# The last layer's feed-forward output map as seven block products instead of eight

**Trace summary.** How to read it: one execution, slowest core, us unless ns; L and a number is a source line. 1 busy time by engine, 2 the same in 40 slices (tenths; PEclk the granted TensorE clock), 3 DMA queues, 4 the chain that set the end, 5 groups by cost and what they waited for, 6 DMA issues and landing times. The chain is left out here.

```text
span 2161.7 us, 35591 instructions
## 1 busy us (share of the span) xinstructions
PE 2109.6 (98%) x14809; PEld 1990.9 (92%) x14809; DVE 1369.6 (63%) x2200; ACT 803.9 (37%) x1228; POOL 233.4 (11%) x124
## 2 busy tenths in 40 slices
PE   8999999999999999999999999999999999999997
PEld 7988887888998999999989988888899899999997
DVE  5765655665448777777767275566644684857575
ACT  4223444443326333233332244444433442423242
POOL 0000000000002142314100000000000030514140
PEclk9999999999999999999999999999999999999999
DMA  6742321112341332322446233111134122232222
GB/s 257 282 170 82 127 82 41 58 50 74 108 167 59 118 119 80 126 92 105 150 160 222 73 119 114 55 50 50 50 110 159 69 74 84 78 98 71 76 84 74
DMA packets 75056, 227.86 MB, mean 105 GB/s; under 512 B 7440, under 2 KB 15248, under 8 KB 74768
## 3 DMA queue, kind: packets, MB, share of 16 engines
q1 hardware_dynamic: 74896, 225.59, 30.3%
HBM read 217.57 MB, written 6.55 MB: 104 GB/s over the span
## 5 line engine op out<-in xcount | busy, mean ns | idle before, releaser
L866 PE MATMUL ps<-H,wr 128*128 128x320 f32 x4128 | 660.2, 314 | 6.2 <-ACT tmp L1572 3.6
L866 PEld LDWEIGHTS ps<-H,wr 128*128 128x128 f32 x4128 | 610.2, 189 | 32.0 <-issue 22.7
L979 PE MATMUL ps<-HF,slot 128*128 128x320 f32 x3360 | 495.2, 309 | 0.2
L979 PEld LDWEIGHTS ps<-HF,slot 128*128 128x128 f32 x3360 | 493.0, 188 | 1.2 <-DVE two L1953 0.8
L1052 PE MATMUL ps<-G,short 128*128 128x320 f32 x2112 | 311.8, 309 | 0.0
L1052 PEld LDWEIGHTS ps<-G,short 128*128 128x128 f32 x2112 | 310.1, 188 | 0.8 <-issue 0.8
L1832 POOL TENSOR_TENSOR ws<-ws 128x1024 f32<-128x1024 f32 x40 | 102.3, 2559 | 1822.3 <-DMA ws<-wff 1577.7
L1929 DVE TENSOR_TENSOR slot<-ws,slot 128x1024 fp32r<-128x1024 f32 (+1 forms) x160 | 222.4, 1393 | 31.7 <-ACT slot L1479 30.4
L1479 ACT ACTIVATE slot<-ws 128x1024 fp32r<-128x1024 f32 (+1 forms) x160 | 151.2, 950 | 237.5 <-PE ps L979 134.3
L2038 DVE SCALAR_TENSOR_TENSOR x<-ps,mod,x 128x128 f32<-128x128 f32 (+2 forms) x240 | 90.6, 433 | 145.1 <-PE ps L1052 102.2
L1903 DVE TENSOR_TENSOR wr<-wst,wr 128x1280 fp32r<-128x1280 f32 (+2 forms) x96 | 138.3, 1442 | 69.2 <-ACT wr L1436 69.0
(11 more groups left out here) (196 smaller groups left out, 2272.5 us busy)
## 6 DMA issues: line engine op xcount, KB each, us to landing
ws<-wff SPq DMA_DIRECT2D x88, 512.0 KB, 4.3
wst<-wgu SPq DMA_DIRECT2D x64, 640.0 KB, 3.9
sm<-adb SPq DMA_DIRECT2D x20, 1024.0 KB, 6.9
wst<-win SPq DMA_DIRECT2D x24, 512.0 KB, 5.0
ws<-wfa SPq DMA_DIRECT2D x32, 384.0 KB, 3.3
bt<-bias SPq DMA_DIRECT2D x32, 320.0 KB, 3.4
ws<-wfb SPq DMA_DIRECT2D x32, 320.0 KB, 3.1
adae<-adb SPq DMA_DIRECT2D x8, 1024.0 KB, 15.3
```

The source lines that it names most:

```text
L866: mm = pe.matmul(out[:, h, 0:TH], w[wi], act[:, ai, k, h * TH:(h + 1) * TH], start=first and i == 0, stop=last and i == 2)
L979: mm = pe.matmul(product_bank(n), slot[w][:, wi, at_:at_ + P], HF[:, form, ai, k, :], start=k == 0 and i == 0, stop=k == HK - 1 and i == 2)
```

**Starting point.**

| what | value |
| --- | --- |
| measured, median of three | 2164.32 us (2162.86 to 2167.41) |
| the profiled execution | 2163.51 us, span 2161.7 us |
| mean granted TensorE clock in it | 0.991 |
| TensorE busy | 2109.6 us (98% of the span), 14809 matmuls |
| VectorE busy | 1369.6 us (63%) |
| ScalarE busy | 803.9 us (37%) |
| GpSimd busy | 233.4 us (11%), 124 instructions |

**Reference program.**

```python
D_MODEL, DEPTH = 1024, 2
D_FF = ((-(-8 * D_MODEL // 3)) + 255) // 256 * 256      # 2816: 22 tiles of 128

    x = x + g1 * (jnp.sum(gates * up, axis=2) @ w_o)
    h2 = rmsnorm(x, norm2_g) * (1.0 + sc2) + sh2
    a, b = jnp.split(h2 @ w_ffn_in, 2, axis=-1)
    return x + g2 * ((jax.nn.silu(a) * b) @ w_ffn_out)
...
y_prompt = rmsnorm(xp, final_norm_g)
y_sample = rmsnorm(xs, final_norm_g)
```

**Modification.** In the second layer alone, the output map of the feed-forward goes by the same seven block products as the hidden tiles. A block is half of a group's hidden tiles by one of two chunks by half of the tokens, so one item makes two chunks, and a group has four items. The groups become 6, 6, 4 and 6 tiles (an even number each), in both layers. Each hidden tile is no longer stored as a high and a low part, but its halves are turned, two tiles at a time, into the seven forms that the products take: three block sums by GpSimd (`tile_sums`), high parts by ScalarE (`tile_hi`), low parts by VectorE (`form_low`). For the output map's weights GpSimd makes the block sums (`item_first`, `item_rest`) and the low halves of two of the four operands (`item_low`); VectorE makes the other two. The products are put together by VectorE and added to x from SBUF.

In the places ahead of a norm (the last chunk of the map before the feed-forward in both layers, and of the first layer's output map) the two halves of the tokens are computed one behind the other, and residual and square are done by halves. The load of the last modulation weights moves from the SyncE queue to ScalarE's, and the second layer's output weights come in two transfers per chunk. Left out below: the copies of the low-half helpers (`item_hi`, `item_lo`, `item_w`, `item_u3`), the loads, the squares, and declarations.

```diff
-GROUPS = (6, 6, 5, 5)
+GROUPS = (6, 6, 4, 6)
...
+def last_items():
+    items = []
+    for g, tiles in enumerate(GROUPS):
+        for i in fast_pairs(g):
+            items.append(Item(FAST * (L - 1) + len(items), g, i, False, i % 2, KD * P // 2))
+        for j in range(KD // 2):
+            items.append(Item(FAST * (L - 1) + len(items), g, j, True, j % 2, tiles // 2 * P))
+    return items
...
+D11, D21, D22, D_T1, D_T2, D_T3, D_T4 = range(7)
+D_MADE = {D11: 1, D_T1: 2, D21: 3, D22: 3, D_T3: 4, D_T2: 5, D_T4: 6}
...
+            def out_seventh(it, n, w, q, f, kk):
+                tiles = GROUPS[it.g] // 2
+                for k in kk:
+                    for i, (wi, ai) in enumerate(((0, 0), (0, 1), (1, 0))):
+                        at_ = q * HW + k * P
+                        mm = pe.matmul(product_bank(n), slot[w][:, wi, at_:at_ + P], tile_form(f, ai, k),
+                                       start=k == 0 and i == 0, stop=k == tiles - 1 and i == 2)
+                if kk[-1] == tiles - 1:
+                    mm.then_inc(prod[n], 1)
+            def out_pair(it):
+                n, tiles = it.n, GROUPS[it.g] // 2
+                ready = 6 * (G0[it.g + 1] // 2 - 1)
+                every, early_, late_ = range(tiles), range(tiles - 1), range(tiles - 1, tiles)
+                def made(f):
+                    if it.i == 0:
+                        pe.wait_ge(d_lo, ready + D_MADE[f])
+                pe.wait_ge(f_lo[GA], n + 1)
+                pe.wait_ge(p1_copied, n)
+                made(D11)
+                out_seventh(it, 1, GA, 0, D11, every)
+                if it.i == 0:
+                    pe.wait_ge(u3_made, n)
+                    made(D_T1)
+                    out_seventh(it, 5, GA, 1, D_T1, every)
+                pe.wait_ge(f_lo[GC], n + 1)
+                pe.wait_ge(c21_made, n)
+                if it.i:
+                    out_seventh(it, 2, GC, 1, D21, every)
+                else:
+                    out_seventh(it, 2, GC, 1, D21, early_)
+                pe.wait_ge(f_lo[GB], n + 1)
+                pe.wait_ge(c12_made, n)
+                if it.i:
+                    out_seventh(it, 6, GB, 0, D_T2, every)
+                    pe.wait_ge(u3_made, n)
+                    out_seventh(it, 5, GA, 1, D_T1, every)
+                    out_seventh(it, 7, GC, 0, D_T3, every)
+                else:
+                    out_seventh(it, 6, GB, 0, D_T2, early_)
+                    out_seventh(it, 7, GC, 0, D_T3, early_)
+                    made(D21)
+                    out_seventh(it, 2, GC, 1, D21, late_)
+                    made(D_T3)
+                    out_seventh(it, 7, GC, 0, D_T3, late_)
+                    made(D_T2)
+                    out_seventh(it, 6, GB, 0, D_T2, late_)
+                pe.wait_ge(u2_made, n + 1)
+                out_seventh(it, 3, GB, 1, D22, every)
+                pe.wait_ge(f_lo[G3], n + 1)
+                made(D_T4)
+                out_seventh(it, 4, G3, 0, D_T4, every)
...
+                def halves_in_turn(c):
+                    w = short[OUT_SLOT[c % 3]][n]
+                    for h in range(2):
+                        for k in range(n):
+                            for i, (wi, ai) in enumerate(((0, 0), (0, 1), (1, 0))):
+                                mm = pe.matmul(ps[:, OUT_BANKS[c % 2][h], 0:TH], w[:, wi, k * P:(k + 1) * P],
+                                               hidden_tile(k)[:, ai, h * TH:(h + 1) * TH],
+                                               start=k == 0 and i == 0, stop=k == n - 1 and i == 2)
+                        mm.then_inc(o_done if h else half_done, 1)
...
+            def item_p1(at_):
+                it = LAST_ITEMS[at_]
+                act.wait_ge(prod[1], it.n + 1)
+                if at_ < PLAIN:
+                    act.wait_ge(pl_b, (L - 1) * PLAIN + at_ + 1)
+                else:
+                    before = LAST_ITEMS[at_ - 2]
+                    if before.out:
+                        act.wait_ge(x_made, x_done(L - 1, before.g, 2 * before.i))
+                    else:
+                        act.wait_ge(h_prod, fast(L - 1, before.g, before.i) + 1)
+                act.activation(side[it.q][:, 1, :], product_bank(1), ACT.Copy).then_inc(p1_copied, 1)
...
+            def tile_hi(g, i):
+                b, made = i // 2, 4 * pairs_before(g, i)
+                wait_hidden(act, g, i)
+                if i % 2 == 0:
+                    act.activation(tile_form(D11, 0, b), hid[0][:, 0, :], ACT.Copy).then_inc(d_hi, 1)
+                    act.wait_ge(d_made, made + 1)
+                    act.activation(tile_form(D_T1, 0, b), hid[0][:, 0, :], ACT.Copy).then_inc(d_hi, 1)
+                    return
+                act.activation(forms_2x(0, b), hid[1], ACT.Copy).then_inc(d_hi, 1)
+                act.wait_ge(d_made, made + 2)
+                act.activation(tile_form(D_T3, 0, b), hid[0][:, 1, :], ACT.Copy).then_inc(d_hi, 1)
+                act.wait_ge(d_made, made + 3)
+                act.activation(tile_form(D_T2, 0, b), hid[0][:, 0, :], ACT.Copy, scale=-1.0).then_inc(d_hi, 1)
+                act.wait_ge(d_made, made + 4)
+                act.activation(tile_form(D_T4, 0, b), hid[1][:, 0, :], ACT.Copy).then_inc(d_hi, 1)
...
+            def item_first(it):
+                n, q = it.n, it.q
+                po.wait_ge(f_lo[GC], n)
+                for h in range(2):
+                    r, fills = item_row(it, h)
+                    po.wait_ge(ld_row[r], 16 * fills)
+                a21 = a_part(q, 2)[:, 0:it.w].rearrange("p (o k) -> p o k", o=1).to_broadcast([P, 2, it.w])
+                po.tensor_tensor(narrow(s3_s1(q), it.w), narrow(a11_a22(q), it.w), a21, ALU.add).then_inc(s_made, 1)
+            def item_rest(it):
+                n, q, w = it.n, it.q, it.w
+                po.wait_ge(s_made, 3 * n + 1)
+                po.wait_ge(f_lo[GB], n)
+                po.tensor_tensor(s2_s4[:, 0, 0:w], a_part(q, 2)[:, 0:w], a_part(q, 0)[:, 0:w], ALU.add).then_inc(s_made, 1)
+                po.wait_ge(s_made, 3 * n + 2)
+                po.tensor_tensor(s2_s4[:, 1, 0:w], s2_s4[:, 0, 0:w], a_part(q, 1)[:, 0:w], ALU.add).then_inc(s_made, 1)
...
+            def item_low(it, w):
+                po.wait_ge(f_hi[w], it.n + 1)
+                src = s2_s4 if w == GB else s3_a12(it.q)
+                po.tensor_tensor(quarters(w, 1, it.w), narrow(src, it.w), quarters(w, 0, it.w).bitcast(F32), ALU.subtract)\
+                    .then_inc(f_lo[w], 1)
+            def tile_sums(g, i):
+                b, made, low = i // 2, 4 * pairs_before(g, i), 6 * pairs_before(g, i)
+                b11, b12, b21, b22 = hid[0][:, 0, :], hid[0][:, 1, :], hid[1][:, 0, :], hid[1][:, 1, :]
+                wait_hidden(po, g, i)
+                if i % 2 == 0:
+                    po.wait_ge(d_lo, low + D_MADE[D11])
+                    po.tensor_tensor(b11, b11, b12, ALU.subtract).then_inc(d_made, 1)
+                    return
+                po.wait_ge(d_made, made + 1)
+                po.tensor_tensor(b12, b22, b12, ALU.subtract).then_inc(d_made, 1)
+                po.wait_ge(d_lo, low + D_MADE[D_T1])
+                po.tensor_tensor(b11, b11, b22, ALU.add).then_inc(d_made, 1)
+                po.wait_ge(d_lo, low + D_MADE[D21])
+                po.wait_ge(d_made, made + 3)
+                po.tensor_tensor(b21, b11, b21, ALU.subtract).then_inc(d_made, 1)
...
+            for at_, it in enumerate(LAST_ITEMS):
+                before = LAST_ITEMS[at_ - 1] if at_ else None
+                after = LAST_ITEMS[at_ + 1] if at_ + 1 < len(LAST_ITEMS) else None
+                if it.out:
+                    item_low(it, GC)
+                    item_low(it, GB)
+                if after and not it.out:
+                    item_first(after)
+                if before and not before.out:
+                    tile_sums(before.g, before.i)
+                if after and it.out:
+                    item_first(after)
+                if after:
+                    item_rest(after)
...
+            def item_p1(it):
+                for sem_ in (p1_copied, prod[2], prod[6]):
+                    ve.wait_ge(sem_, it.n + 1)
+                t = side[it.q]
+                ve.tensor_tensor(t, two_products(2, 6), broadcast(t[:, 1, :]), ALU.add).then_inc(u2_made, 1)
+            def item_u2(at_):
+                it = LAST_ITEMS[at_]
+                before = LAST_ITEMS[at_ - 2] if at_ >= 2 else None
+                for sem_ in (prod[7], prod[5], u2_made):
+                    ve.wait_ge(sem_, it.n + 1)
+                if before and before.out:
+                    ve.wait_ge(x_made, x_done(L - 1, before.g, 2 * before.i + 1))
+                else:
+                    pair_ = pairs_before(before.g, before.i) if before else 0
+                    ve.wait_ge(d_made, 4 * pair_ + 4)
+                    ve.wait_ge(d_lo, 6 * pair_ + D_MADE[D_T4 if it.q else D_T2])
```

(168 more changed lines are left out.)

173 lines of the change are left out of this document (152 added, 21 removed).

**Effect.** Run time went up by 5.4%.

The kernel became slower: 2282.63 us, median of three (2282.27 to 2283.66), against 2164.32 us. The ratio is 1.0544, with a 95% interval of 1.053 to 1.0559. 2156 us were predicted, in a range of 2146 to 2163.

What follows compares the result with a forecast made beforehand. The prediction took TensorE to bound the kernel where the change acts, the second layer's feed-forward. It summed 2164.3 - 19.4 - 2 + 6 + 4 + 3 = 2155.9, say 2156 us, with a range of 2146 to 2163.

Steps and rivals of the forecast that it cites:

- The matmuls that go: Second layer's feed-forward output map: seven block products for eight remove 132 of 1056 matmuls at 147 ns, 19.4 us off.
- GpSimd's passes in an item: Output item of a six-tile group: three passes over 768 elements, two over 384, estimated 8.5 us beside 9.3 us of matmuls.
- the small group: Four-tile group of the output map: GpSimd about 6.8 us, VectorE 7 us or more, beside TensorE's 6.2 us; 4 us added.
- slips: Elsewhere: the chain of forms behind each last hidden tile and VectorE's waits in order for GpSimd; 3 us added.
- that number in hand: VectorE's subtraction over 1024: 1.22 us alone, 2.13 us overlapping a GpSimd pass, so its low halves stretch as well.
- strongest way to the other side: GpSimd and VectorE exclude each other, pacing all sixteen output items, 1.5 us late each: 24 us, 2173 us; slower had 0.09.
- The first item of a group: Each group's first output item: third product waits until VectorE adds second and sixth, about 1.5 us, four times, 6 us.
- The halves ahead of the norms: Ahead of three norms, halves in turn shorten residual and square by some 0.8 us each, 2 us off in all.

**Why the prediction was wrong.**

**The main cause.** The kernel became 118.3 us slower, above all because GpSimd's passes hold VectorE's additions into x. Those now take both sources from SBUF (the finished product and x), where the additions of before took the product from PSUM. Three of them stand ahead of the sum that frees a PSUM bank for the next item's second product; they took 1.22, 1.73 and 1.40 us on average, 4.36 us together, instead of 0.35, 0.74 and 0.54. With nothing changed but their source, read from PSUM, the kernel took 2220.1 instead of 2282.6 us: 62.5 us, over half of the loss, though every pass of GpSimd stayed in place (the region of PSUM holds no product, so that kernel leaves out the layer's result), and TensorE's waits for that sum fell from 67.9 to 25.9 us. Not only the new passes hold them: at the end of a group it is also the weight sums of the next hidden tiles, which GpSimd made before as well, when the additions read PSUM and took 0.54 us for 320 columns. The other parts are the order (with the sum put ahead of the additions and nothing else changed the kernel took 2232.9 us, 49.8 us less, but only 27.9 us less beside short passes of GpSimd), the hold on forms and low halves, and what the waits do to TensorE's clock.

**The matmuls that go.** The prediction took 132 matmuls off at 147 ns, 19.4 us. The count was right. The price held only for a TensorE that does not wait: with GpSimd's new passes cut to 8 columns, so that most of their sums are left out, an item's 63 matmuls took 9.47 us behind a wait of 0.4 us, 150 ns each, while in the changed kernel the 924 took 182 ns each.

**GpSimd.** This is the step that failed. The prediction added up GpSimd's passes in an item, 8.5 us beside 9.3 us of TensorE, saw that they fit, and charged 4 us for the small group and 3 us for slips. It treated GpSimd as a pace. As a pace it was sized well: the five passes of an item of a six-tile group took 8.2 us on average, and the trace of the changed kernel names GpSimd as releaser of none of TensorE's waits. The damage lies in what a pass does to VectorE, and the prediction had that number in hand (1.22 us alone, 2.13 us beside a pass), but used it for the low halves alone and added it to VectorE's sum of work. It did not see that the additions into x, whose product moves from PSUM to SBUF, become such operations too, and that the sum that TensorE waits for next stands behind them. Its strongest way to the other side named the two engines' exclusion, with 24 us at 1.5 us an item; one item of the changed kernel shows 3.85 us of wait, and the waits of the stage came to 85.7 us.

The 4 us for the small group fit a part that is no hold. With the new passes at 8 columns TensorE still waited 1.4 and 1.7 us at its two middle items, though no addition was held: the way from an item's products through VectorE's sums and additions to the sum that TensorE needs is longer there than the 6.4 us of its next products.

The page "SBUF — State Buffer" of the Trainium skill says, under "Who interferes with whom", that a VectorE instruction with two SBUF inputs contends with a GpSimd instruction that reads SBUF, and that the one that comes second is blocked until the other has finished. The traces agree: an addition of 320 columns took 0.55 us alone, and 2.08 us beside a pass of 2.25 us that had begun 0.51 us before.

**The first item of a group.** The prediction had 1.5 us for the wait until VectorE has added the second and sixth product, 6 us in all. It was 11.9 us in four waits, the longest 3.2 us. With GpSimd's new passes cut to 8 columns these waits were 4.1 us in four, so the dependency was sized about right, and the rest is again the hold, now on a form and a low half that stand ahead of that sum. Timeline of the first of these waits in the changed kernel:

```profile
1814.12 2.08 POOL L2148 TENSOR_TENSOR ws<-ws 128x768 f32<-128x768 f32 x1
...
1814.70 1.84 DVE L2400 TENSOR_TENSOR gf<-two,gf 128x320 fp32r<-128x320 f32 x1 [0.19 <-ACT gf L1716]
...
1816.47 1.35 DVE L2343 TENSOR_TENSOR slot<-ws,slot 128x384 fp32r<-128x384 f32 x1
...
1818.61 7.01 PE L1141 MATMUL ps<-gf,slot 128*128 128x320 f32 x27 [3.17 <-DVE two L2350]
```

The form takes 1.84 us and the low half 1.35, where unheld ones take 0.48 and 0.55: 2.2 of the 3.17 us.

**TensorE's clock.** The prediction had no term for it. Windows of the changed kernel: length, then busy time of TensorE (and count of matmuls), weight loads, VectorE, ScalarE and GpSimd, then granted clock, DMA share and GB/s.

```profile
1818.61:1825.62 7.01, 7.01 (x27) 6.75 (x27) 5.75 (x7) 1.37 (x2) 5.79 (x4) 0.56 0.39 113
1808.67:1815.43 6.76, 6.76 (x47) 6.50 (x45) 5.27 (x6) 3.22 (x7) 5.85 (x5) 1.00 0.01 2
1829.37:1841.43 12.06, 12.06 (x63) 11.79 (x63) 6.03 (x9) 3.06 (x4) 2.94 (x2) 0.76 0.22 65
```

The stretch that follows TensorE's wait of 3.17 us at 1815.4 us runs at a granted clock of 0.56, mostly the lower of its two levels (1.2 of 2.4 GHz), and 27 matmuls take 7.01 us, 260 ns each. The 63 behind the next wait of 3.75 us take 12.06 us at 0.76. So a wait of 3 to 4 us is paid for again behind its end (a wait of 0.4 us is not: 63 matmuls took 9.47 us behind one), and VectorE, which needs those products for its sums, gets them later. The same matmuls were busy for 42.6 us more in the stage than at the rate of before, at a mean granted clock of 0.91 there instead of 1.00; with the additions reading PSUM the longer busy time was 20.7 us, with GpSimd's new passes cut to 8 columns 20.8 us, and with the sum ahead of the additions beside that 11.4 us. "TensorE: Matmul & The Clock Gate" of the Trainium skill (Part 1) says that the array falls to half its clock when idle and comes back when busy; the windows agree.

**The halves ahead of the norms.** 2 us were credited, 0.8 us for each of three norms. The time from the first matmul on the sums of squares to the first product that takes the norm's result fell from 9.6 to 7.7 us at the end of the first layer, and did not fall ahead of the two feed-forwards (9.4 us both times, and 8.8 against 8.9). So the sum was about right, but one place gave all of it.

**What the prediction put at nothing.** It had no term for the new group sizes of the first layer, nor for the end. TensorE waited 4.0 us behind the first layer's group of four tiles for a low half, and the products of the last feed-forward's stage started 5.5 us later. From the last product to the end it took 20.5 us instead of 14.6: an item makes two chunks, and behind its last product VectorE still had additions, a block sum and sums of squares to do, for which TensorE waited 4.7 us, where before it waited 1.1 us for the last square.

**What stays open.** With GpSimd's new passes cut to 8 columns and the sum that TensorE needs ahead of the additions, 2185.4 us were left, 19.5 us above the 2165.9 us of the kernel before beside it. Its trace shows 21.7 us of waits in the stage, for the first sum of an item and for a low half behind the additions, and 11.4 us of longer busy time. No run took them away, and none put GpSimd's whole work to places where nothing is held, so whether the seven products can pay in this stage was not shown.

**What to carry to other kernels.**

Before work goes to an idle GpSimd, list VectorE's operations that take both sources from SBUF and follow each to what waits behind it in VectorE's program; a pass costs up to its own length each time it meets one (here 1.5 us for a pass of 2.25), however well its total fits. When a result moves from PSUM to SBUF, its consumers join that list. Where TensorE is busy all the time, price a recurring wait of 3 to 4 us at one and a half times its length: 85.7 us of waits came with 42.6 us of longer busy time here.

**What the runs showed of the hardware.**

An operation on very little data can be held for a whole pass. Timeline of the kernel after:

```profile
1822.40 1.82 POOL L2161 TENSOR_TENSOR slot<-ws,slot 128x768 fp32r<-128x768 f32 x1 [1.22 <-ACT slot L1679]
1822.42 1.83 DVE L2462 TENSOR_SCALAR am<-mod 128x16 f32<-128x16 f32 x1
```

Sixteen columns take 1.83 us, from 0.02 us behind the pass's start to 0.03 us behind its end, and this operation has a single tensor source. With GpSimd's new passes at 8 columns the same operation took 0.2 us. The page "SBUF — State Buffer" of the Trainium skill ("Who interferes with whom") says that copies and operations with a scalar can run in modes that use both SBUF ports, and contend then; the row agrees. Sums with a source in PSUM were not held: the 34 of L2350 from 1780 us on in the kernel after took 810 to 826 ns, with GpSimd at work beside many of them.
